# Token columns of every product cut as 512, 512 and 64 instead of 384, 384 and 320

**Profile.** The page is one execution under the profiler, slowest core; times in us unless marked ns, Lnnn a source line. Parts: engine busy times, 40 slices in busy tenths (PEclk is TensorE's granted clock), DMA queues, the critical chain, the costliest instruction groups (busy, mean ns, idle before and its releaser), DMA issues.

```text
span 2130.7 us, 28703 instructions
## 1 busy us (share of the span) xinstructions
PE 2020.4 (95%) x11649; PEld 1898.3 (89%) x11649; DVE 774.4 (36%) x1298; ACT 477.2 (22%) x667; POOL 202.4 (10%) x276
## 2 busy tenths in 40 slices
PE   7699999999999999899899987999999999999996
PEld 3499999999999999656599986999999999999995
DVE  2732222212223322323453547323432443244335
ACT  2222222213333333301121102111111111111114
POOL 3401008200000000023100003000000000000003
PEclk9799999999999999969999997999999999999998
DMA  8545334443333333566464220111111111111102
GB/s 253 177 132 163 122 122 131 143 133 95 96 95 106 105 95 106 139 176 208 141 216 123 82 70 11 50 40 49 39 49 39 49 39 44 45 39 49 39 30 84
DMA packets 227230, 209.18 MB, mean 98 GB/s; under 512 B 13395, under 2 KB 202631, under 8 KB 227167
## 3 DMA queue, kind: packets, MB, share of 16 engines
q1 hardware_dynamic: 218046, 174.70, 27.4%
q10 hardware_dynamic: 7721, 29.25, 3.4%
q0 software_dynamic: 1408, 4.46, 0.7%
HBM read 154.13 MB, written 54.37 MB: 98 GB/s over the span
## 4 chain that ended last, share of the span: by engine, by line
PE 89%; DVE 5%; DMA 2%; ACT 1%; issue 1%; SPq 0%; ACTq 0%; DVEq 0%; POOL 0%; POOLq 0%
PE dense L1637 77%; PE misc L1945 2%; PE misc L1726 1%; PE misc L1849 1%; PE misc L1853 1%; PE misc L1932 1%; PE misc L1822 1%; DMA out_dram<-cst 1%; DVE stage L1165 1%; PE misc L1851 1%; DVE act_lo L1172 1%; PE misc L1751 1%; PE misc L1750 1%; DVE stage L1166 1%; DVE hmT L1610 1%
## 5 line engine op out<-in xcount | busy, mean ns | idle before, releaser
L1637 PE MATMUL dense<-act_hi,w_hi 128*128 128x384 f32 (+1 forms) x2808 | 659.6, 343 | 34.9 <-DVE act_lo L1172 32.6
L1637 PE MATMUL dense<-act_lo,w_hi 128*128 128x384 f32 (+1 forms) x2808 | 627.3, 332 | 0.0
L1637 PE MATMUL dense<-act_hi,w_lo 128*128 128x384 f32 (+1 forms) x2808 | 627.0, 331 | 0.0
L1637 PEld LDWEIGHTS dense<-act_hi,w_hi 128*128 128x128 f32 x2808 | 486.6, 190 | 58.8 <-issue 37.4
L1637 PEld LDWEIGHTS dense<-act_hi,w_lo 128*128 128x128 f32 x2808 | 484.1, 190 | 9.9 <-issue 9.9
L1637 PEld LDWEIGHTS dense<-act_lo,w_hi 128*128 128x128 f32 x2808 | 483.1, 190 | 8.3 <-issue 8.3
L1157 DVE TENSOR_TENSOR w_lo<-raw,w_hi 128x1024 fp32r<-128x1024 f32 x139 | 176.7, 1272 | 470.6 <-ACT w_hi L799 469.8
L799 ACT ACTIVATE w_hi<-raw 128x1024 fp32r<-128x1024 f32 x139 | 147.2, 1060 | 356.4 <-PE dense L1637 355.3
L1637 PE MATMUL dense<-a_hi,w_hi 128*128 128x384 f32 x528 | 116.4, 328 | 2.5 <-DVE a_lo L1588 2.5
L1637 PE MATMUL dense<-a_lo,w_hi 128*128 128x384 f32 x528 | 116.9, 329 | 0.0
L1602 DVE SCALAR_TENSOR_TENSOR hmT<-dense,mod,hmT 128x768 f32<-128x768 f32 x88 | 89.5, 1017 | 72.4 <-PE dense L1637 71.9
(11 more groups left out here) (278 smaller groups left out, 1553.7 us busy)
## 6 DMA issues: line engine op xcount, KB each, us to landing
z_scratch<-stage ACTq DMA_DIRECT2D x52, 544.0 KB, 2.7
raw<-in_w_in_dram SPq DMA_DIRECT2D x53, 512.0 KB, 3.8
ada_w<-in_w_ada_dram SPq DMA_DIRECT2D x24, 1024.0 KB, 5.2
raw<-in_w_gate_up_dram SPq DMA_DIRECT2D x44, 512.0 KB, 3.7
stage<-z_scratch SPq DMA_DIRECT2D x24, 544.0 KB, 3.8
raw<-in_w_down_dram SPq DMA_DIRECT2D x22, 512.0 KB, 3.5
oin<-z_scratch SPq DMA_DIRECT2D x16, 544.0 KB, 4.7
qkv<-z_scratch SPq DMA_DIRECT2D x8, 1024.0 KB, 6.2
```

Source lines behind the costliest of these rows:

```text
L1637: ins = pe.matmul(tile(k, c), w[:, n % 2, off:off + P], x[:, xr, t0:t1], start=(first and p == 0), stop=(last and p == 2))
```

**Starting point.**

| what | value |
|---|---|
| executions timed | 2136.97 and 2115.75 us |
| span of the profiled execution | 2130.7 us |
| TensorE matmuls busy | 2020.4 us, 95% |
| TensorE weight loads busy | 1898.3 us, 89% |
| VectorE / ScalarE busy | 774.4 us, 36% / 477.2 us, 22% |
| matmuls of the three-pass products (L1637) | 3 x 2808 + 3 x 528 = 10008, so 3336 passes |
| 1350 to 2100 us: matmuls busy, granted clock | 743.82 of 750 us, 1.00 |
| 200 to 600 us: matmuls busy, granted clock | 395.16 of 400 us, 0.99 |
| 1170 to 1350 us: matmuls busy, granted clock | 156.59 of 180 us, 0.91 |

**Computes.**

```python
h = rmsnorm(x, g_mix) * (1 + sc1) + sh1
z = h @ w_in                                   # 1024 -> 6664 columns
u, q, k, v, o, ig, fg, gp, gm = jnp.split(z, IN_SPLITS, axis=-1)
y_pool, new_hist = pool_mixer(u, pool_hist, pos0, w_pool, s_pool)
hm, C1, n1, m1 = mlstm_mixer(qf, kf, vf, igf, lff, C0, n0, m0)
...
merged = jax.nn.sigmoid(gp) * (y_pool @ w_bp) + jax.nn.sigmoid(gm) * (y_ml @ w_bm)
x = x + gt1 * (merged @ w_out)                 # gt1: one vector for the prompt, one per sample batch
h2 = rmsnorm(x, g_ffn) * (1 + sc2) + sh2
gate, up = jnp.split(h2 @ w_gu, 2, axis=-1)    # 1024 -> 2 x 2816
x = x + gt2 * ((jax.nn.silu(gate) * up) @ w_down)
```

**Modification.** The three stretches of token columns become 512, 512 and 64 wide, so that the first two hold the prompt and the third the samples. Every operation that empties a tile follows: its first part covers 1024 columns and its second 64. In the two residual additions, where the prompt's gate was applied in two operations (768 and 256 columns), one operation now covers all 1024, and three operations for a tile are left instead of four.

```diff
-CH = ((0, 384), (384, 768), (768, T))
+CH = ((0, 512), (512, SEQ), (SEQ, T))
...
         def tile_wide(k):
-            return dense[:, 3 * (k % 2):3 * (k % 2) + 2, 0:384]
+            return dense[:, 3 * (k % 2):3 * (k % 2) + 2, :]
...
         def wide(ap):
-            return ap[:, 0:768].rearrange("p (c t) -> p c t", c=2)
+            return ap[:, 0:SEQ].rearrange("p (c t) -> p c t", c=2)
...
                 act.activation(wide(dst), tile_wide(k), func, scale=scale, **kw_)
-                return act.activation(dst[:, 768:T], tile(k, 2), func, scale=scale, **kw_)
+                return act.activation(dst[:, SEQ:T], tile(k, 2), func, scale=scale, **kw_)
...
                     dve.scalar_tensor_tensor(out=wide(x1), in0=tile_wide(t), scalar=gt[:, 0:1], in1=wide(x1),
                                              op0=ALU.mult, op1=ALU.add)
-                    dve.scalar_tensor_tensor(out=x1[:, 768:SEQ], in0=tile(t, 2, 0, 256), scalar=gt[:, 0:1],
-                                             in1=x1[:, 768:SEQ], op0=ALU.mult, op1=ALU.add)
                     g = gsm[:, o % 2, :]
-                    dve.tensor_tensor(smp3(g), smp3(tile(t, 2, 256, 320)), per_batch(gt[:, 1:GRP]), ALU.mult
+                    dve.tensor_tensor(smp3(g), smp3(tile(t, 2)), per_batch(gt[:, 1:GRP]), ALU.mult
                                       ).then_inc(tile_free[t % 2], 1)
```

More of the change, by code:

```diff
@@ L875, in _ @@
             s = 3 * (T_GATE % 2)
-            act.activation(wide(gates[:, :]), dense[0:8, s:s + 2, 0:384], ACT.Identity, bias=gbias[:, 0:1]
+            act.activation(wide(gates[:, :]), dense[0:8, s:s + 2, :], ACT.Identity, bias=gbias[:, 0:1]
                            ).then_inc(gates_ready, 1)
-            act.activation(gates[:, 768:T], dense[0:8, s + 2, 0:320], ACT.Identity, bias=gbias[:, 0:1]
+            act.activation(gates[:, SEQ:T], dense[0:8, s + 2, 0:SMP], ACT.Identity, bias=gbias[:, 0:1]
                            ).then_inc(gates_ready, 1)
@@ L892, in evac @@
                 else:
-                    act.activation(stage[:, k % 2, 768:T], tile(k, 2), func).then_inc(tile_free[k % 2], 1)
+                    act.activation(stage[:, k % 2, SEQ:T], tile(k, 2), func).then_inc(tile_free[k % 2], 1)
             def store(k, dst, i=0, per=0):
@@ L1196, in take_x @@
                 dve.tensor_copy(wide(xT[:, k, :]), tile_wide(k))
-                dve.tensor_copy(xT[:, k, 768:T], tile(k, 2)).then_inc(tile_free[k % 2], 1)
+                dve.tensor_copy(xT[:, k, SEQ:T], tile(k, 2)).then_inc(tile_free[k % 2], 1)
             link(dve.memset(rcol[:, :], 0.0))
@@ L1391, in _ @@
                                          op0=ALU.mult, op1=ALU.subtract)
-                dve.scalar_tensor_tensor(out=lo[:, 768:T], in0=tile(k, 2), scalar=sc, in1=hi[:, 768:T],
+                dve.scalar_tensor_tensor(out=lo[:, SEQ:T], in0=tile(k, 2), scalar=sc, in1=hi[:, SEQ:T],
                                          op0=ALU.mult, op1=ALU.subtract).then_inc(tile_free[k % 2], 1)
@@ L1401, in gated @@
                 dve.tensor_tensor(wide(dst), tile_wide(k), wide(sg), ALU.mult)
-                dve.tensor_tensor(dst[:, 768:T], tile(k, 2), sg[:, 768:T], ALU.mult).then_inc(tile_free[k % 2], 1)
+                dve.tensor_tensor(dst[:, SEQ:T], tile(k, 2), sg[:, SEQ:T], ALU.mult).then_inc(tile_free[k % 2], 1)
             with dve.Fori(0, H // 2) as i:
@@ L1526, in residual @@
                 wait_full(dve, gin_in, 16 + j, i, 2, 16)
-                link(dve.tensor_tensor(smp3(gsm[:, 0, :]), smp3(tile(k, 2, 256, 320)), per_batch(gt[:, 1:GRP]), ALU.mult))
+                link(dve.tensor_tensor(smp3(gsm[:, 0, :]), smp3(tile(k, 2)), per_batch(gt[:, 1:GRP]), ALU.mult))
                 dve.scalar_tensor_tensor(out=wide(x1), in0=tile_wide(k), scalar=gt[:, 0:1], in1=wide(xin),
                                          op0=ALU.mult, op1=ALU.add)
-                dve.scalar_tensor_tensor(out=x1[:, 768:SEQ], in0=tile(k, 2, 0, 256), scalar=gt[:, 0:1],
-                                         in1=xin[:, 768:SEQ], op0=ALU.mult, op1=ALU.add)
                 dve.tensor_tensor(x1[:, SEQ:T], gsm[:, 0, :], xin[:, SEQ:T], ALU.add).then_inc(tile_free[k % 2], 1)
@@ L1559, in _ @@
                     dve.tensor_tensor(wide(s), wide(hmT[:, k, :]), tile_wide(T_N2), ALU.mult)
-                    dve.tensor_tensor(s[:, 768:T], hmT[:, k, 768:T], tile(T_N2, 2), ALU.mult).then_inc(x1n_ready, 1)
+                    dve.tensor_tensor(s[:, SEQ:T], hmT[:, k, SEQ:T], tile(T_N2, 2), ALU.mult).then_inc(x1n_ready, 1)
                 dve.wait_ge(x1n_ready, k + 1)
@@ L1585, in ffn_dve @@
                     dve.tensor_tensor(wide(a32[:, f, :]), tile_wide(t), wide(sil[:, :]), ALU.mult)
-                    dve.tensor_tensor(a32[:, f, 768:T], tile(t, 2), sil[:, 768:T], ALU.mult).then_inc(a32_ready, 1)
+                    dve.tensor_tensor(a32[:, f, SEQ:T], tile(t, 2), sil[:, SEQ:T], ALU.mult).then_inc(a32_ready, 1)
                     dve.wait_ge(ahi_ready, i * 2 + (f + 1))
@@ L1687, in turn_x @@
                     rows = P if j < 8 else SMP
-                    c = j // 3
-                    ins = pe.transpose(tile(k, c, P * (j - 3 * c), P * (j - 3 * c) + rows),
+                    c = j // 4
+                    ins = pe.transpose(tile(k, c, P * (j - 4 * c), P * (j - 4 * c) + rows),
                                        xtok[0:rows, j, P * k:P * k + P], ident[0:rows, 0:rows])
```

**Effect.** New time over old: 1.108, so slower.

The change makes the kernel slower by 11%: 2361.70 and 2361.86 us in two executions, against 2126.36 us before, a ratio of 1.108 (95% interval 1.104 to 1.112). The profiled execution spans 2360.0 us, 229.3 us more than the one of before.

A forecast was written before the change was run, and what follows sets the result against it. TensorE's three-pass products were taken to bound the kernel: a pass of 2 x 229 + 110 = 568 ns, 68 ns more, adds 227 us over 3336 passes, less 10 to 15 us in waits; 2335 us, range 2270 to 2390.

The forecast's parts named there:

- What bounds the kernel: Three-pass products: TensorE sets the time, with 77% of the chain and no gaps between passes, so one pass's cost decides.
- The pace of narrow matmuls: In each pass: a 128x128 load takes about 0.11 us, hidden beside 320 columns but not beside 64 (27 + 16 ns).
- One of the two groups: Plain float32 matmuls of 128 columns: sixteen 128x128 loads take 1.90 us, about 0.11 us each, read as the loads' pace.
- The wide matmuls: The two 512-column matmuls of each pass: 229 ns each, within a pass of 568 ns.
- What falls into waits: Where TensorE waits for others anyway: some 10 to 15 us of the added 227 us falls there.
- Cheaper emptying: Emptying tiles on VectorE, 36% busy and mostly waiting for TensorE: returns only a few microseconds, at the ends of stages.
- The way to the other side: Load after the 64-column matmul already fetched during the 512-column one: pass stays 500 ns, about 2123 us; within 2%, chance 0.06.

**Why the prediction was right.**

The main cause of the slowdown is that a matmul of 64 columns is too short to hide the load of the next matmul's weights: it occupies TensorE for about 108 ns where its columns need 27, and it does so in each of 3336 passes (a pass is three matmuls, one for each stretch of token columns, with one block of weights). A pass went from 499 to 573 ns, and of these 3336 x 74 = 247 us the profiled execution grew by 229.3.

- **What bounds the kernel.** The prediction held that the products set the time and that the cost of one pass is the sum. Right: in the feed-forward part the stage grew by 108.2 us, and 1464 passes at 74 ns make 108.3.
- **The pace of narrow matmuls.** The prediction took 0.11 us for a load of 128 x 128 from two groups of small plain float32 matmuls and assumed that the products' loads cost the same. Right: with the narrow matmul left out of 2015 passes each of those passes lost about 110 ns, and with a third stretch of 192 columns instead of 64 that stretch still cost 108 ns. That it is the load, and not the width of the others, was shown by halving the load alone: with 64 weight columns for the first wide matmul in 2015 passes, all streams unchanged, the kernel took 2265.54 instead of 2361.78 us, and the narrow matmul's time fell from 108 to 55 ns.
- **One of the two groups agreed by luck.** The matmuls of 128 columns, 0.11 us apart, were read as paced by their loads, but the trace of before also has plain float32 matmuls of 257 columns, at a granted clock of 1.00 (timeline; then a window with the busy us of the five engines, the clock, DMA share and GB/s). Below them stand loads of the other group, single columns, at two granted clocks (timeline; then windows of TensorE):

```profile
1027.63 7.14 PE L1932 MATMUL misc<-cs,qm 128*64 128x257 f32 x32 [0.75 <-DVE pTS L1427]
...
1027.60:1034.00 6.40, 6.37 (x30) 4.04 (x31) 0.55 (x2) 0.00 (x0) 5.89 (x7) 1.00 0.58 170
...
56.98 1.19 PEld L1704 LDWEIGHTS misc<-ones,xssq 128*128 128x128 f32 x10
57.00:58.00 1.00, 1.00 (x10) 1.00 0.81 186
...
58.22 1.19 PEld L1704 LDWEIGHTS misc<-ones,xssq 128*128 128x128 f32 x5
58.50:59.30 0.80, 0.80 (x5) 0.50 1.09 387
```

  The matmuls of 257 columns follow each other by 0.22 us, twice the time of their columns at 2.4 GHz; at that pace 128 columns take 0.11 us whatever is loaded. So this group shows no more than that a load takes at most 0.11 us. The group with single columns does show the load: between 57 and 58 us, at a granted clock of 1.00, its loads start 0.11 us apart, and between 58.5 and 59.3 us, at 0.50, 0.21 us apart.
- **The wide matmuls.** They were put at 229 ns, 512 columns and 16 ns, with the fixed cost spread evenly over the three. This was the term that was mis-sized: they take 235 and 230 ns, and 231.5 without the narrow one. That is 7 ns more for the two, against 2 less for the narrow one, and makes the pass 573 instead of 568 ns, 17 us over all passes; another 4 us come from the pass of before, 498.8 and not 500 ns. Together this is most of the distance between the forecast of 2335 us and the 2361.78 us measured; what is left is less than the 21 us between the two executions of before.
- **What falls into waits.** 10 to 15 us were expected to be absorbed where TensorE waits for others. The stages show it: from the first product up to the feed-forward part 1872 passes would have added 138.5 us, and the stages grew by 123.6, so 15 us were absorbed, 7 of them in the sample heads.
- **Cheaper emptying.** A few microseconds were expected at the ends of stages. This is not shown. The stage behind the last product went from 34.7 to 31.8 us, but the kernel without the narrow matmul, which empties its tiles in the same way, took 37.2 us there, so 2.9 us are within what this stage varies by. No run took the emptying by itself; the kernels with 448 and 416 columns keep the old four operations and follow the same costs of a pass, so it has no visible part in the slowdown.
- **The way to the other side.** The strongest way to no change was that the next load is fetched already during the wide matmul. It is not: in the trace after, the load for the next pass starts at 1700.18 us, together with the narrow matmul, and in the feed-forward part, 1500 to 1900 us, no load of the products starts before the matmul ahead of its own.

The Trainium skill, "TensorE: Matmul & The Clock Gate", section "LDWEIGHTS (loading the stationary operand)", gives the time of a load as its columns divided by 1.2, in nanoseconds, whatever the rows; for 128 columns that is an estimate of 107 ns and for 64 of 53 ns. The traces agree: 108 ns, and 55 with the columns halved; that the rows play no part is shown by no run here. The Trainium skill's "Perfetto Trace Analysis", section "Identifying the Most-Contended Engine", wants the distance of a TensorE kernel from the roofline judged by its useful work (MFU) and by the busy share of its weight loads, not of its matmuls. Here the two shares agree with it: that of the matmuls rose from 95% to 96% while the kernel became 11% slower, and that of the loads fell from 89% to 79%. Neither tells that the load is what the pass now waits for.

**What to carry to other kernels.**

In these kernels a matmul costs the longer of its own stream (with 10 to 22 ns beside it) and the load of the next weights, so cut the columns of a product evenly enough that no piece streams for less than a load: here the limit lies between 192 and 256 columns beside a load of 128 x 128, and 512 + 512 + 64 takes 15% longer for each pass than 384 + 384 + 320 with the same columns and as many matmuls. Measure that load once from a row of matmuls of very few columns in the trace at hand, so that it can't be their own stream that is read; multiply the distance of two starts by the clock granted there (0.11 us at 1.00 and 0.21 us at 0.50 are the same load here), and compare it with the narrowest piece before changing any widths. Whether fewer operations to empty a tile are worth anything was not tested here.

**What was not expected of the hardware.**

The record of a matmul can contain its wait for the weights: behind the 64-column matmul, the first wide one is recorded 0.03 us later but is 0.48 us long, and it is the next load, 0.11 us after the load before it, that tells when it really began. Gaps between records would have pointed at no wait at all, for TensorE is shown busy throughout 1500 to 1900 us in both kernels. The cost beside the columns also isn't the same for all: by the starts of loads 14 to 16 ns for each of 384, 384 and 320 columns, 16 to 22 ns for the wide ones of the other three splits, and 10 ns for a third of 256. And plain float32 matmuls streamed at half the pace of the products, whose operands are of type float32r: 257 columns took 0.22 us at a granted clock of 1.00, where 512 columns of the products took 0.23.
